# Norm factors applied behind the products, cross attention head by head, memory rows in fp32, and a first stage tile by tile

### Which function is being tuned?

```python
def rms_norm(x, gain):
    return x * rsqrt(mean(x * x, -1) + 1e-6) * gain

h = rms_norm(x, g_pre_mix)
proj = h @ w_in                          # r, k, v, lora, q, k, v, two gates
y_a = rwkv7_time_mix(...)                # ends in a norm over each of 16 groups of 64 columns
y_b = chunk_attention(q, k, v, rel_bias)
mixed = sigmoid(z_ga) * (y_a @ w_branch_a) + sigmoid(z_gb) * (y_b @ w_branch_b)
x = x + rms_norm(mixed @ w_out, g_post_mix)
h = rms_norm(x, g_pre_cross)
m = rms_norm(mem, g_mem)                 # 256 memory tokens
x = x + rms_norm(memory_cross_attention(h, m, w_q, w_kv, w_o), g_post_cross)   # 4 heads of 128
h = rms_norm(x, g_pre_ffn)
x = x + rms_norm((silu(h @ w_gate) * (h @ w_up)) @ w_ffn_out, g_post_ffn)      # hidden width 2816
```

### Which lines change?

The first phase works tile by tile: squares, roots, scaling and the halves are interleaved in the programs of ScalarE and VectorE, and the high parts of the two weight blocks come in between. The blocks mk, mv, l1 and l2 become whole, with the memory's transposed rows kept once in fp32; the branch-b weights get other buffers and waits. In the tail the units of wa, wo, co and fd come left half first, then right half (by_side). The square of the left half, and its product with the gains, are made behind the right half's products. The factor comes as Exp of minus a half of Ln on ScalarE, and the next stage's input is made as (product x both gains) x factor + (residual x gain); the residual itself is added apart. The norm before cross attention goes into the softmax's scale, that before the feed-forward stage into the Silu and the product with it. Queries are whole products, made transposed, head by head, with scores and softmax of one head beside the next head's queries. Four units of fd stand ahead of the last hidden_T, and the output goes in two halves. The last two gain rows are issued ahead of wa's later splits, and VectorE waits for the middle three ahead of its first merge. POOL makes two products with gains.

```diff
-WHOLE_BLOCKS = ("r", "aq")
+WHOLE_BLOCKS = ("r", "aq") + tuple(f"{name}{h}" for name in ("mk", "mv") for h in range(4)) + ("l1", "l2")
...
+            for i in range(4):
+                square(i)
+                if i:
+                    root(i - 1)
+            root(3)
+            act.wait_ge(par_in, 16)
+            square(4)
+            square(5)
+            root(4)
+            high(0, (0, 1))
+            square(6)
+            root(5)
+            high(0, (2, 3))
+            square(7)
+            root(6)
+            root(7)
+            high(0, range(4, KT))
+            weights_high(0)
+            high(1, range(4))
+            weights_high(1)
+            high(1, range(4, KT))
...
+            for i in range(4):
+                mean(i)
+                if i:
+                    normed(i - 1)
+            normed(3)
+            mean(4)
+            mean(5)
+            normed(4)
+            vec.wait_ge(par_in, 16)
+            low(0, (0, 1))
+            mean(6)
+            normed(5)
+            low(0, (2, 3))
+            mean(7)
+            normed(6)
+            normed(7)
+            low(0, range(4, KT))
             vec.wait_ge(rel_in, 16)
             nc.vector.tensor_copy(ext[:, 0:511], ext[:, 511:512].broadcast_to([2 * PAIRS, 511])).then_inc(ext_made, 1)
             nc.vector.memset(ext[:, 511 + REL:EXT], 0.0).then_inc(ext_made, 1)
+            low(1, range(KT))
...
-    b_homes = [vz[:], L[:], bt[:], kq[:], kt_[:], flat(bias[:]), flat(A_lane[:]), kz[:]]
+    mem_T = [ap.rearrange("p (k t) -> p k t", t=MEM) for ap in (vz[:], flat(bias[:]))]
+    b_homes = [L[:], bt[:], kq[:], kt_[:], flat(A_lane[:]), vz[:], flat(bias[:]), kz[:]]
...
+                w = loaded(pe, name, i)
+                for kt in range(KT):
+                    last = mm(banks[0][:, mem_cols], w[:, kt], mem_T[kt // 4][:, kt % 4], start=kt == 0, stop=kt == KT - 1)
+                last.then_inc(done, 1)
...
-WHOLE = ("co",)
+WHOLE = ("cq", "co")
...
+            queries(0)
+            queries(1)
             for h in range(MH):
+                scores(h)
+                if h + 2 < MH:
+                    queries(h + 2)
+            probs_T(0)
+            probs_T(1)
             for h in range(MH):
+                attended(h)
+                if h + 2 < MH:
+                    probs_T(h + 2)
+            for n in range(MH):
+                pe.wait_ge(o_copied, 1 + n % 2)
+                gemm_unit("co", n, 4, lambda kt: oT[:, kt], MH)
...
+                if n == EARLY_DOWN:
+                    hidden_T(FFN // FN - 1)
...
+            def factor(n, sums, bias):
+                act.wait_ge(n_sq, 4 * n + 2)
+                go(stat(n, LOG), sums, ACT.Ln, scale=1.0 / D, bias=bias).then_inc(n_sq, 1)
+                act.wait_ge(n_sq, 4 * n + 3)
+                go(stat(n, RS), stat(n, LOG), ACT.Exp, scale=-0.5).then_inc(n_sq, 1)
+            def factor_of_product(n, name, bank):
+                act.wait_ge(u_done, MIDDLE[name])
+                go(mixed[:, half(0)], span(bank, HALF), ACT.Square, accum_out=stat(n, SUM0)).then_inc(n_sq, 1)
+                act.wait_ge(n_sq, 4 * n + 1)
+                go(stat(n, BIAS), stat(n, SUM0), ACT.Identity, scale=1.0 / D, bias=eps[:, 0:1])
+                act.wait_ge(u_done, LAST[name])
+                go(mixed[:, half(1)], span(bank + 1, HALF), ACT.Square, accum_out=stat(n, SUM1)).then_inc(n_sq, 1)
+                factor(n, stat(n, SUM1), stat(n, BIAS))
+            def factor_of_residual(n):
+                act.wait_ge(x_made, n // 2 + 1)
+                go(mixed[:], x[:], ACT.Square, accum_out=stat(n, SUM1)).then_inc(n_sq, 2)
+                factor(n, stat(n, SUM1), eps[:, 0:1])
...
+            high_of(span(0, D), yT_mm, 0, yT_copied)
             act.wait_ge(y_gated, 2)
             load_rows(range(ROW_PLACES, GAIN_ROWS), rows_in3)
+            used("wa", range(6))
             act.wait_ge(u_done, LAST["wa"])
+            high_of(span(0, D), mT_mm, 0, mT_copied)
+            used("wa", (6, 7))
+            used("wo", range(4))
+            act.wait_ge(mT_mm, 2)
+            factor_of_product(NORM_POST_MIX, "wo", 2)
+            act.wait_ge(cT_mm, 1)
+            go(wide(hT)[:, half(0)], span(0, HALF), ACT.Copy).then_inc(cT_copied[0], 1)
+            factor_of_residual(NORM_PRE_CROSS)
+            act.wait_ge(n_sq, 4 * NORM_PRE_CROSS + 4)
+            for h in range(MH):
+                act.wait_ge(s_max, 2 * h + 2)
+                go(pr[:, h], e.ps[s_bank[h]][:, 0:MEM], ACT.Exp, scale=stat(NORM_PRE_CROSS, RS), bias=sm[:, 1, h:h + 1], accum_out=sm[:, 2, h:h + 1]).then_inc(s_exp, 1)
+            for h in range(MH):
+                act.wait_ge(pT_mm, h + 1)
+                go(pT[:, h], e.ps[pT_bank[h]][:, 0:2 * P], ACT.Copy).then_inc(pT_copied, 1)
+            used("wo", range(4, 8))
             used("cq")
+            factor_of_product(NORM_POST_CROSS, "co", 4)
+            high_of(span(0, D), hT_mm, 0, hT_copied)
             used("co")
+            used("f0g", (0, 1))
+            factor_of_residual(NORM_PRE_FFN)
+            used("f0g", (2, 3))
             nc.scalar.preload_act_table_set(SILU_SET)
+            act.wait_ge(n_sq, 4 * NORM_PRE_FFN + 4)
...
+            def next_input(n, bank):
                 for h in range(2):
+                    vec.wait_ge(n_sq, 4 * n + 1 + h)
+                    if h == 0:
+                        vec.wait_ge(gains_made if n else gains_own, 2)
+                    tt(tmp[:, half(h)], span(bank + h, HALF), both_gains[:, half(h)], ALU.mult).then_inc(gained_rows, 1)
+                vec.wait_ge(n_sq, 4 * n + 4)
+                for h in range(2):
+                    vec.wait_ge(gained_rows, n + h + 1)
+                    stt(out=tmp[:, half(h)], in0=tmp[:, half(h)], scalar=stat(n, RS), in1=x_gained[:, half(h)], op0=ALU.mult, op1=ALU.add).then_inc(hx_made, 1)
+            def gained_half(bank, row, h):
+                tt(mixed[:, half(h)], span(bank + h, HALF), gain_row(row)[:, half(h)], ALU.mult).then_inc(gained_u, 1)
+            def residual(n):
+                vec.wait_ge(gained_u, n + 2)
+                stt(out=x[:], in0=mixed[:], scalar=stat(n, RS), in1=x[:], op0=ALU.mult, op1=ALU.add).then_inc(x_made, 1)
...
+            split(0)
+            low_of(span(0, D), yT_copied, 0, yT_lo)
+            for k in range(1, SPLIT_RING):
                 split(k)
             for h in range(2):
+                tt(sg[:, 1, half(h)], span(4 + h, HALF), sg[:, 1, half(h)], ALU.mult).then_inc(scaled_b, 1)
+            used("wa", range(4))
+            vec.wait_ge(rows_in2, 16 * 3)
+            vec.wait_ge(x_in, 16)
+            tt(x_gained[:], x[:], gain_row(ROW_PRE_CROSS), ALU.mult).then_inc(gains_own, 1)
+            def merge(h):
+                vec.wait_ge(u_done, (MIDDLE, LAST)[h]["wa"])
+                vec.wait_ge(scaled_b, h + 1)
+                tt(mixed[:, half(h)], span(2 + h, HALF), sg[:, 0, half(h)], ALU.mult).then_inc(merged, 1)
+                vec.wait_ge(merged, 2 * h + 1)
+                tt(mixed[:, half(h)], mixed[:, half(h)], sg[:, 1, half(h)], ALU.add).then_inc(merged, 1)
+            merge(0)
+            used("wa", (4, 5))
+            merge(1)
+            tt(both_gains[:], gain_row(ROW_POST_MIX), gain_row(ROW_PRE_CROSS), ALU.mult).then_inc(gains_own, 1)
+            low_of(span(0, D), mT_copied, 0, mT_lo)
+            used("wa", (6, 7))
+            used("wo", range(4))
+            next_input(NORM_POST_MIX, 2)
+            vec.wait_ge(cT_mm, 2)
+            nc.vector.tensor_copy(wide(hT)[:, half(1)], span(1, HALF)).then_inc(cT_copied[1], 1)
             for h in range(2):
+                gained_half(2, ROW_POST_MIX, h)
+            residual(NORM_POST_MIX)
...
+            query(0)
+            query(1)
+            largest(0)
+            query(2)
+            largest(1)
+            query(3)
+            largest(2)
+            probabilities(0)
+            largest(3)
+            for h in range(1, MH):
+                probabilities(h)
+            for g in range(2):
+                vec.wait_ge(o_mm, 2 * g + 2)
+                nc.vector.tensor_copy(wide(oT[:, 2 * g:2 * g + 2]), e.ps[6 + g][:, 0:2 * P]).then_inc(o_copied, 1)
+            used("wo", range(4, 8))
             used("cq")
+            next_input(NORM_POST_CROSS, 4)
+            gained_half(4, ROW_POST_CROSS, 0)
+            low_of(span(0, D), hT_copied, 0, hT_lo)
+            gained_half(4, ROW_POST_CROSS, 1)
+            residual(NORM_POST_CROSS)
...
+            pool.wait_ge(x_made, 1)
+            pool.wait_ge(rows_in3, 16 * 2)
+            tt(both_gains[:], gain_row(ROW_POST_CROSS), gain_row(ROW_PRE_FFN), ALU.mult).then_inc(gains_made, 1)
+            tt(x_gained[:], x[:], gain_row(ROW_PRE_FFN), ALU.mult).then_inc(gains_made, 1)
...
```

(31 more changed lines are left out.)

379 lines of the change are left out of this document (143 added, 236 removed).

### What did one profiled run look like?

The page is one execution under the profiler, slowest core; times in us unless marked ns, Lnnn a source line. Parts: engine busy times, 40 slices in busy tenths (PEclk is TensorE's granted clock), DMA queues, the critical chain, the costliest instruction groups (busy, mean ns, idle before and its releaser), DMA issues. The chain is left out here.

```text
span 964.4 us, 20672 instructions; the slowest of 8 cores (942.0 to 964.4 us)
## 1 busy us (share of the span) xinstructions
PE 858.0 (89%) x8878; PEld 696.4 (72%) x8878; DVE 542.0 (56%) x1050; ACT 452.6 (47%) x669; POOL 233.4 (24%) x106
## 2 busy tenths in 40 slices
PE   2699899999999999999999999999795666599986
PEld 2578689788788788788788788569751554399865
DVE  2512684683684683684684683564113763278865
ACT  5435463463463463463463462543202444377763
POOL 0214507107108108008008106025102000000000
PEclk9899999999999999999999999997786665789977
DMA  7312313203203212203202213743606980369992
GB/s 243 121 65 80 102 45 92 87 25 94 85 25 94 85 30 93 81 28 92 83 26 79 72 30 129 227 131 110 198 1 214 317 284 0 120 200 334 335 316 82
DMA packets 37803, 117.09 MB, mean 121 GB/s; under 512 B 4016, under 2 KB 5056, under 8 KB 37584
## 3 DMA queue, kind: packets, MB, share of 16 engines
q1 hardware_dynamic: 31360, 101.07, 33.3%
q10 hardware_dynamic: 6352, 14.69, 4.9%
HBM read 115.17 MB, written 5.82 MB: 125 GB/s over the span
## 5 line engine op out<-in xcount | busy, mean ns | idle before, releaser
L623 PE MATMUL banks<-act_hi,w_hi 128*128 128x512 f32 (+2 forms) x608 | 226.2, 372 | 8.9 <-PEq L231 6.8
L624 PE MATMUL banks<-act_lo,w_hi 128*128 128x512 f32 (+2 forms) x608 | 211.4, 348 | 0.5 <-issue 0.5
L625 PE MATMUL banks<-act_hi,w_lo 128*128 128x512 f32 (+2 forms) x608 | 210.7, 347 | 0.0
L551 POOL TENSOR_TENSOR w_lo<-w_raw,w_hi 128x1024 fp32r<-128x1024 f32 x41 | 98.6, 2406 | 320.5 <-ACT w_hi L921 320.5
L623 PEld LDWEIGHTS banks<-act_hi,w_hi 128*128 128x128 f32 x608 | 117.4, 193 | 34.6 <-issue 11.8
L1660 DVE TENSOR_TENSOR tail_w_low<-tail_w_ring,tail_w_high 128x704 fp32r<-128x704 f32 (+1 forms) x106 | 106.7, 1022 | 37.6 <-ACT tail_w_high L1559 35.9
L624 PEld LDWEIGHTS banks<-act_lo,w_hi 128*128 128x128 f32 x608 | 117.7, 194 | 11.8 <-issue 2.6
L625 PEld LDWEIGHTS banks<-act_hi,w_lo 128*128 128x128 f32 x608 | 117.4, 193 | 12.0
L1559 ACT ACTIVATE tail_w_high<-tail_w_ring 128x704 fp32r<-128x704 f32 (+1 forms) x106 | 95.1, 899 | 56.6 <-PE banks L1458 38.0
L1244 DVE TENSOR_TENSOR lane_products<-a_lanes,inverse_lanes 128x126 f32<-128x126 f32 (+22 forms) x248 | 79.2, 319 | 6.6
L1246 DVE TENSOR_TENSOR inverse_lanes<-inverse_lanes,lane_products 128x126 f32<-128x126 f32 (+22 forms) x248 | 67.9, 274 | 8.5
(11 more groups left out here) (298 smaller groups left out, 1576.7 us busy)
## 6 DMA issues: line engine op xcount, KB each, us to landing
w_raw<-in_wblocks SPq DMA_DIRECT2D x59, 512.0 KB, 3.7
tail_w_ring<-in_units SPq DMA_DIRECT2D x46, 512.0 KB, 10.1
tail_w_ring<-in_ffn_units SPq DMA_DIRECT2D x64, 352.0 KB, 7.3
bias_scratch<-ext_scratch SPq DMA_DIRECT2D x8, 640.0 KB
bias<-bias_scratch ACTq DMA_DIRECT2D x8, 640.0 KB, 4.4
x_tok<-in_x_win SPq DMA_DIRECT2D x8, 512.0 KB, 11.0
w_raw<-in_mix_units SPq DMA_DIRECT2D x8, 512.0 KB, 4.1
tail_gain_rows<-in_g_rows ACTq DMA_DIRECT2D x7, 512.0 KB, 12.8
```

The source lines that it names most:

```text
L551: tt(wlo[:, n % SPLITS], loaded(pool, *SPLIT_BLOCKS[n]), whi[:, n % SPLITS].bitcast(F32), ALU.subtract).then_inc(w_lo, 1)
L623: mm(to, whi[:, s, kt], e.hi[:, kt, cols], start=kt == 0, stop=False)
L624: mm(to, whi[:, s, kt], e.lo[:, kt, cols], start=False, stop=False)
L625: last = mm(to, wlo[:, s, kt], e.hi[:, kt, cols], start=False, stop=kt == KT - 1)
```

### How long did it take before?

| | |
|---|---|
| time, median of 3 runs | 966.47 us (965.34 to 967.56) |
| profiled execution | 966.2 us |
| span of its slowest core (7) | 964.4 us |
| spans of the eight cores | 942.0 to 964.4 us |
| mean granted TensorE clock of core 7 | 0.919 |
| TensorE busy | 858.0 us (89%) |
| VectorE, ScalarE, POOL busy | 542.0, 452.6, 233.4 us |
| moved by DMA | 117.09 MB |

### What was expected?

The prediction took chains of dependent steps, not busy engines, to bound the stretches where TensorE idles; -3.8 - 4 - 3.2 - 15 - 5.1 + 1 - 6.5 - 1.5 = -38.1 from 966.2 gives 928 us, range 915 to 944.

### Did it help?

Run time went down by 4.2%.

The changed kernel takes 924.75 us (921.9 to 925.83, four executions) against 967.01 for the kernel before beside it, 42 us less; the ratio on record is 0.9584, interval 0.9556 to 0.9611, so 4.2% faster. Forecast were 928 us, 38 less, in a range of 915 to 944. Ratios leave out executions in a slower state, which variants of either kernel have now and then (one of the kernel before took 1051.46 here); a median of four counts them, and times listed singly do not include them.

A forecast was written before the change was run, and what follows sets the result against it.

The forecast's parts named there:

- cross attention: First Square after wo to co's end: 30 us against 45, so -15; 36 if queries ran at 1.2 GHz.
- the way into the feed-forward stage: Co's end to the first feed-forward product: 4.6 us in place of 9.7, so -5.1.
- hidden heads: In cross attention, heads' copies, maxima and exponentials hide behind the next heads' queries; about 4.5 us stay after the last.
- Norm phase: Start to the first mixing product: tile-by-tile work gives -3.8 us, bounds -5.9 and 0; bias copies counted at 0.5.
- Memory rows: Memory iteration with rows in fp32: -4 us taken, between -6.3 at full clock and +0.9 if not.
- the 3.4 us before the products of line 642: Memory iteration: TensorE wait written as issue, counted as gone within 6.0 us of removed waits.
- a rival: Full clock: gaps gone, TensorE runs memory rows, queries and co at full clock; 919 us, chance 0.13.
- Branch a: Wa to wo: wa and wo start 3.2 us earlier; wa's right-half products cover the left merge's wait for gain rows.
- Feed-forward and down products: Feed-forward +1.0 for ScalarE's added work; down products -6.5 from early units, bounds -3 and -7.2; together -5.5.
- weights: Weights pace the end: early down units wait for the DMA stream and the 6.5 goes; 935 us, chance 0.12.
- the reduced clock: Granted clock near 0.8 reaches the feed-forward products, 15 us more, some 5 hidden; 938 us, chance 0.08.
- three signs: Query chain over 36 us, weights waited for in down products, or clock under 1.0 in the feed-forward stage.

The follow-up runs named there:

- serial_heads: The changed kernel with all four heads' queries first, then all four heads' scores, each engine's order to match; 923.45 us, one execution.
- ext_early: The changed kernel with VectorE's two bias copies ahead of the first token group's last four low halves, where POOL is idle; 919.96 us, ratio 0.9595.
- m_only: The kernel before with the memory rows in fp32 alone; 954.25 us, ratio 0.995 (0.9909 to 0.9992).
- gains_late: The changed kernel with VectorE's gain-row wait and both gain products moved behind the merged rows' low halves; 917.38 us, ratio 0.9508.
- early0: The changed kernel with the last hidden block transposed ahead of all down products, as before the change; 932.01 us.
- ring14: The changed kernel with 14 places for weight units in place of 9; 924.91 us.
- fd_half: The changed kernel loading half of each down projection unit (256 KB of 512), output wrong; 917.8 us, ratio 0.9595.
- t_only: The kernel before with the tail's part of the change alone; 926.45 us, ratio 0.966 (0.9618 to 0.9701).

### Why was the prediction right, by its steps?

**Where the time was read.** The chains behind the products were the bound: cross attention and the way into the feed-forward stage give 21 of the 42 us on the slowest core, forecast 20.1. The chain from the right half's Square to the queries was costed at 3.9 and is 3.65 (774.76 to 778.41); from the full-width Square to the first query product it was 9.67.

**Cross attention.** 29.5 us on the slowest core for 30 forecast, 24.7 at full clock for 25.5. The terms were right because TensorE's own records fill the stretch: it is busy 26.2 of 29.5 us. The reason given for hidden heads was not needed (serial_heads), and the halving gave 1 us a norm. What the rest is worth step by step, the queries as whole transposed products, the norm's factor in the softmax and the residual apart, no run took apart; the trace shows only the chain above and the wait for the softmax, 5.0 to 1.1.

**Norm phase.** 2.9 on the mean for 3.8, 1.3 on the slowest core; the copies of the bias columns had been costed at 0.5 and the longer one alone takes 1.93 beside POOL, so that term was mis-sized by 1.5, of which 1.4 comes back by moving it (ext_early).

**Memory rows.** 2.6 to 2.9 us on the mean of the cores for 4 (m_only), between the bounds -6.3 and +0.9. The products came as costed, mk and mv records 0.22 us apart on every core, but a wait did not go: of the 3.4 us before the products of line 642, counted as gone, 1.73 stay, and 1.2 to 3.0 more stand before the last products of b_lower on the cores of the changed kernel, where none stood. m_only has both, so they come with this part; as the trace names no releaser, their cause stays open. The 8.8 of the slowest core in that stretch is mostly clock, which the forecast had put into a rival.

**Branch a.** The step that failed, without showing in the number: the wait for the gain rows was expected and said to be covered by the right half of wa. It is not. The wait itself ended in time, at 752.48, before wa's last product ended near 753.4; what had no term is the work behind it, x_gained, the left merge, two splits and the right merge. Wait and gain work cost 4.7 us from wa to wo (gains_late). The sum held because no gain had been counted there.

**Feed-forward and down products.** -5.5 forecast, -3.8 on the slowest core and -3.3 on the mean. The early units are worth 4.6 to 4.8 (early0), not 6.5: wait and restart are real, 6.1 and 2.0, but without the early units the stream gives 3.5 of them back, where the sum had put 0.7. Both rivals that speak of this stage are true on different cores, weights (ring14, fd_half) and the reduced clock (core 6 at 0.81, 108.5 us, where cores at full clock take 103.5 to 105.7).

**The limiter rule.** The Trainium skill ("TensorE: Matmul & The Clock Gate", Part 1: The HAM clock gate) gives the reduced clock to a whole die. The granted 0.81 agrees with its 13/16, but here it came by pairs: cores 6 and 7 had 0.81 from 830 to 855 us, while cores 4 and 5 of the same die, at the same products, had 1.00. The measurement decides.

**Luck in the number.** 924.75 for 928 is closer than the steps were. On the slowest core the norm phase and the feed-forward and down products gave 4.2 us less than forecast; the two rows of the memory stretch gave 6.6 more, most of it clock. Of the three signs that the prediction named for being wrong two came, each on some cores: weights waited for in the down products (fd_half) and a clock under 1.0 in the feed-forward stage.

What is open: what makes a pair fall to 0.8. Neither the memory rows nor the tail alone did it, but on that chip ext_early, which has all parts, did not do it either; and gains_late, with the least idle time before wo, had it in some executions.

### What carries over to other kernels?

Before a wait is put into an engine's program, list what stands behind it: a wait for rows needed 20 us later cost 4.7 us, because merges and weight splits queued behind it. When a stage's chain has been shortened, ask what its products and its stream each take: reordering steps that TensorE's records already cover bought 0.2 us, five more places for weights 5 us on the cores that weights paced. And read a gain on the slowest core beside the clock of its pair, or on the mean of the cores.

### What was not expected of the hardware?

A VectorE copy of 511 columns takes 0.41 us alone and 1.93 when it starts 0.72 us into a POOL operation of 2.38. The granted clock of about 0.8 in the feed-forward stage fell on pairs of cores: one to three pairs in every execution of the changed kernel in its first runs and on the second chip, cores 0 and 1 in one of fd_half on the third, none in the profiled executions of t_only and ext_early on the first. Down products at full clock, with weights there, take 30.9 to 31.0 us on six cores.
